# Token-mixing backbone on one core: first FFN part of two tiles in eight products, and a last FFN in eight products of 512 columns

### What does this kernel compute?

```python
def swiglu(h, w13, w2):
    gate, up = jnp.split(h @ w13, 2, axis=-1)
    return (jax.nn.silu(gate) * up) @ w2
...
h_lat = h_lat + 0.5 * m_lat[2] * swiglu(modulate(rms_norm(h_lat, norm_g[i, 0]), m_lat[0], m_lat[1]), ffn_w13[i, 0], ffn_w2[i, 0])
h_ctx = h_ctx + 0.5 * m_ctx[2] * swiglu(modulate(rms_norm(h_ctx, norm_g[i, 0]), m_ctx[0], m_ctx[1]), ffn_w13[i, 0], ffn_w2[i, 0])
...
if not last:
    h_ctx = h_ctx + 0.5 * m_ctx[8] * swiglu(modulate(rms_norm(h_ctx, norm_g[i, 2]), m_ctx[6], m_ctx[7]), ffn_w13[i, 1], ffn_w2[i, 1])
```

### What was edited?

The parts become 2, 4, 4, 4, 4 and 4 tiles. Both blocks of the first part are done in eight products over all 8 input tiles, with no sums. In the last FFN (512 tokens) every block is, with 512 columns in one product instead of twice 256. The token sums of the other FFNs move from GpSimd to VectorE, behind the second block's weight splits. The root of the token sums goes ahead of the first weights on ScalarE, and the low halves of these weights are made while TensorE spreads the root. The guests' place among loads and output products and the order of additions change with it. The core of the diff:

```diff
-        FF_PARTS = tuple((f0, min(4, NF - f0)) for f0 in range(0, NF, 4))
+        FF_PARTS = ((0, 2),) + tuple((f0, 4) for f0 in range(2, NF, 4))
...
+        def dve_rstd(dve, n, segs, meanwhile=None):
             first = segs[0][0] // P
             dve.wait_ge(rstd_ready, 4 * n + 1)
             nc.vector.reciprocal(tok_rms[:, first:], tok_rms[:, first:]).then_inc(rstd_ready, 1)
@@ -523,6 +523,8 @@
             shape = [P, T // P - first, P]
             nc.vector.tensor_tensor(rstd_diag[:, first:, :], bc(ident[:, :], 1, shape), bc(tok_rms[:, first:], 2, shape),
                                     ALU.mult).then_inc(rstd_ready, 1)
+            if meanwhile is not None:
+                meanwhile()
             dve.wait_ge(rstd_ready, 4 * n + 4)
...
+        def lone(n):
+            return n == 2 * DEPTH - 1
+
+        def whole(n, f):
+
+            return lone(n) or f < WHOLES
+
+        def pieces(n, f):
+            return KH if whole(n, f) else PIECES
...
+            def free(what):
+                earlier = load_first[LOADS * n + load_of[what] - 1] if n > 0 or load_of[what] > 0 else 0
+                if earlier > 0:
+                    sp.wait_ge(piece_used, earlier)
...
                 group(part, 0)
+                if part == 0:
+                    sp_ada_guest(sp, n, 0, 0)
                 group(part, 1)
                 sp_ada_guest(sp, n, part, 1)
...
             act_root(act, norm, segs)
+            for f in range(WHOLES):
+                for j in range(KH):
+                    act_piece(act, n, f, j)
...
+            def split_weights():
+                for j in range(KH):
+                    dve_piece(dve, n, 0, j)
+
+            dve_rstd(dve, norm, segs, split_weights)
...
+            for j in range(KH):
+                dve_piece(dve, n, 1, j)
...
+            def whole_block(first, m, b, arriving=False, joins=None):
+
+                if m is not None:
                     pe.wait_ge(hidden_ready, m - 1)
+
+                def product(g, k, first_k, last_k):
+                    place = 2 * (k // KH) + g
+                    c0 = k % KH * P
+                    w = [w_hi[:, KH * b + place, c0:c0 + P], w_lo[:, b, place, c0:c0 + P]]
+                    for q, (wo, xo) in enumerate(PASSES):
+                        if lone(n):
+                            mm = pe.matmul(PS[:, 4 * b + 2 * g, 0:SEQ], w[wo], lone_x(xo)[:, k, :],
+                                           start=(first_k and q == 0), stop=(last_k and q == 2))
+                            continue
+                        for s in range(2):
+                            mm = pe.matmul(PS[:, 4 * b + 2 * g + s, 0:half], w[wo], x_places(xo, n, k, half)[:, s, :],
+                                           start=(first_k and q == 0), stop=(last_k and q == 2))
+                    return mm
+
+                if arriving:
+                    pe.wait_ge(w_low_ready, first + KH)
+                    for at, k in enumerate(K_ORDER):
+                        pe.wait_ge(x_low_ready, SPLIT_X[norm] + at + 1)
+                        for g in range(2):
+                            mm = product(g, k, at == 0, at == KT - 1)
+                else:
+                    for g in range(2):
+                        for half_k in range(2):
+                            pe.wait_ge(w_low_ready, first + 2 * half_k + g + 1)
+                            if joins is not None and half_k == 0:
+                                pe.wait_ge(ffn_added, joins + KT - 1 + g)
+                            for k in range(KH * half_k, KH * half_k + KH):
+                                mm = product(g, k, k == 0, k == KT - 1)
+                mm.then_inc(piece_used, KH)
...
+                        if group == 0 and j < 2:
+                            pe.wait_ge(w_low_ready, start + j + 1)
+                            out(part, group, j, range(tiles - 1))
+                            if j == 1:
+                                pe.wait_ge(hidden_ready, m + tiles)
+                                for one in range(2):
+                                    out(part, group, one, (tiles - 1,)).then_inc(piece_used, 1)
+                            continue
...
+            def lone_window(f):
+                piece_done(f, KH)
+                sc.activation(hid_flat[:, tile_of(f), a:T], PS[:, 4 * (f % 2), 0:SEQ], ACT.Silu).then_inc(silu_ready, 1)
+                hidden_high(f, 1)
+                if f > 0:
+                    following(f, range(GROUP))
...
+            def sum_x():
+
+                left, right = slice(a, a + half), slice(a + half, T)
+                y0, y1 = xn_ffn[:, 0:KH, :], xn_ffn[:, KH:KT, :]
+                sums = combined_of[n, 0] - SUMMED_X
+                combine(x_sums[:, X_T1, :, 0:half], y0[:, :, right], y0[:, :, left], ALU.subtract)
+                combine(x3_raw[:, :, 0:half], y1[:, :, right], y0[:, :, right], ALU.subtract)
+                dve.wait_ge(combined, sums + 1)
+                combine(x_sums[:, X_T2, :, 0:half], y1[:, :, right], x_sums[:, X_T1, :, 0:half], ALU.subtract)
+                dve.wait_ge(combined, sums + 3)
+                combine(x_sums[:, X_T4, :, 0:half], y1[:, :, left], x_sums[:, X_T2, :, 0:half], ALU.subtract)
...
+            def lone_window(f):
+                gated(f, 1)
+                t = tile_of(f)
+                combine(hid_flat[:, FF_MAX + t, a:T], hid_flat[:, t, a:T], PS[:, 4 * (f % 2) + 2, 0:SEQ], ALU.mult)
+                hidden_low(f)
+                if f > 0:
+                    following(f, range(GROUP))
...
+                    sum_x()
+                    x_low(0, X_T2)
+                    x_low(1, X_T1)
+                    products(0)
+                    following(1, range(GROUP))
+                    x_low(2, X_T4)
+                    hidden_low(0)
+                    products(1)
+                    hidden_low(1)
```

More of the change, by code:

```diff
@@ new lines, in pieces, with count_ffn @@
+        def pieces(n, f):
+            return KH if whole(n, f) else PIECES
+        piece_of, load_of, part_of = {}, {}, {}
+        load_first, high_free, silus_of, combined_of = [], [], {}, {}
+        def count_ffn():
+            number, silus, sums, last_use = 0, 0, 0, {}
+            for n in range(2 * DEPTH):
+                sums += 0 if lone(n) else SUMMED_X
+                load = 0
+                for part, (f0, tiles) in enumerate(FF_PARTS):
+                    for what in [*range(f0, f0 + tiles), (part, 0), (part, 1)]:
+                        block = type(what) is int
+                        piece_of[n, what], load_of[what] = number, load
+                        load_first.append(number)
+                        if block:
+                            part_of[what] = part
+                            silus_of[n, what], combined_of[n, what] = silus, sums
+                            silus += 1 if lone(n) else 2 if whole(n, what) else 3
+                            sums += 1 if lone(n) else 2 if whole(n, what) else 9
+                        for j in range(pieces(n, what) if block else GROUP):
+                            high = high_place(n, what, j)
+                            high_free.append(last_use.get(high, -1) + 1)
+                            last_use[high] = number
+                            number += 1
+                        load += 1
@@ new lines, in high_place, with loaded, tile_of, next_load @@
+        def high_place(n, what, j):
+            if type(what) is int:
+                return KH * (what % 2) + j if whole(n, what) else j
+            return GROUP * what[1] + j
+        count_ffn()
+        def loaded(n, what):
+            return 64 * (LOADS // 2 * n + load_of[what] // 2 + 1)
+        def tile_of(f):
+            return f - FF_PARTS[part_of[f]][0]
+        def next_load(f):
+            part = part_of[f]
+            return f + 1 if f + 1 < sum(FF_PARTS[part]) else (part, 0)
@@ L639, in sp_ffn @@
             w2 = ffn_w2[layer, which].rearrange("(k p) f -> p k f", p=P)
+            def free(what):
+                earlier = load_first[LOADS * n + load_of[what] - 1] if n > 0 or load_of[what] > 0 else 0
+                if earlier > 0:
+                    sp.wait_ge(piece_used, earlier)
             def block(f):
[L642 to L649, removed]
+                b = load_of[f] % 2
+                free(f)
+                for place, (g, half) in zip((0, 1, 2, 3) if whole(n, f) else (GATE0, DIFF, GATE1, UP1),
+                                            ((0, 0), (1, 0), (0, 1), (1, 1))):
+                    dst = w_raw[:, b, place, :].rearrange("p (k c) -> p k c", k=KH)
+                    sp.dma_start(dst, w13[:, half * KH:(half + 1) * KH, g, f * P:(f + 1) * P]).then_inc(raw_landed[b], 16)
             def group(part, g):
                 f0, tiles = FF_PARTS[part]
[L653 to L657, removed]
+                b = load_of[part, g] % 2
+                free((part, g))
                 for j in range(GROUP):
                     k = GROUP * g + j
```

(234 more changed lines are left out.)

207 lines of the change are left out of this document (79 added, 128 removed).

### Where does the old version spend its time?

One profiled execution on the slowest core, in us unless ns is written; L12 is line 12 of the kernel. 1 busy time (PEld: TensorE's weight loads), 2 busy tenths in 40 slices (PEclk: granted clock), 3 DMA queues, 4 the chain that ended last, 5 costly groups with the idle time before them and its releaser, 6 DMA issues. The chain is left out here.

```text
span 4561.6 us, 110143 instructions
## 1 busy us (share of the span) xinstructions
PE 4129.8 (91%) x47245; PEld 3711.8 (81%) x47245; DVE 2499.6 (55%) x4364; ACT 1546.0 (34%) x2824; POOL 827.0 (18%) x915
## 2 busy tenths in 40 slices
PE   6999989999869998999989999998999599978887
PEld 4998877898659986899978999777888399957876
DVE  5555565454474344655656555564544744446656
ACT  4232243332342232433334233243332522234333
POOL 4221200330000100322113222102320001003231
PEclk8999999999879998999989999999999699998998
DMA  5333331001100011222223333321002000032222
GB/s 187 102 102 119 107 104 55 16 3 38 39 2 4 4 63 38 93 84 83 87 70 106 104 103 103 122 64 29 2 16 63 0 4 4 4 98 67 84 86 69
DMA packets 409104, 288.24 MB, mean 63 GB/s; under 512 B 13438, under 2 KB 366180, under 8 KB 408164
## 3 DMA queue, kind: packets, MB, share of 16 engines
q1 hardware_dynamic: 408676, 281.86, 20.1%
HBM read 270.27 MB, written 11.53 MB: 62 GB/s over the span
## 5 line engine op out<-in xcount | busy, mean ns | idle before, releaser
L842 PE MATMUL PS<-x_hi,w_hi 128*128 128x384 f32 (+1 forms) x2352 | 769.5, 327 | 69.4 <-DVE w_lo L741 26.0
L842 PE MATMUL PS<-x_lo,w_hi 128*128 128x384 f32 (+1 forms) x2352 | 766.0, 326 | 0.0
L842 PE MATMUL PS<-x_hi,w_lo 128*128 128x384 f32 (+1 forms) x2352 | 765.4, 325 | 0.0
L718 ACT ACTIVATE w_hi<-w_raw 128x512 fp32r<-128x512 f32 x780 | 430.2, 610 | 890.3 <-POOL w_raw L693 807.6
L741 DVE TENSOR_TENSOR w_lo<-w_raw,w_hi 128x512 fp32r<-128x512 f32 (+1 forms) x796 | 554.3, 734 | 201.3 <-ACT w_hi L718 197.8
L842 PEld LDWEIGHTS PS<-x_hi,w_hi 128*128 128x128 f32 x2352 | 454.1, 193 | 78.6 <-DVE w_lo L741 43.6
L842 PEld LDWEIGHTS PS<-x_lo,w_hi 128*128 128x128 f32 x2352 | 454.1, 193 | 0.6
L842 PEld LDWEIGHTS PS<-x_hi,w_lo 128*128 128x128 f32 x2352 | 454.0, 193 | 0.0
L688 POOL TENSOR_TENSOR w_raw<-w_raw 128x512 f32<-128x512 f32 x84 | 120.4, 1433 | 1804.6 <-DMA w_raw<-in_ffn_w_dram 1449.9
L1061 DVE SCALAR_TENSOR_TENSOR arena<-PS,mod,arena 128x256 f32<-128x256 f32 (+1 forms) x336 | 200.2, 631 | 345.9 <-PE PS L874 345.7
L991 DVE TENSOR_TENSOR hid_flat<-hid_flat,PS 128x384 f32<-128x384 f32 (+1 forms) x596 | 296.5, 515 | 151.2 <-PE PS L842 147.9
(11 more groups left out here) (355 smaller groups left out, 8127.4 us busy)
## 6 DMA issues: line engine op xcount, KB each, us to landing
w_raw<-in_ffn_w_dram SPq DMA_DIRECT2D x512, 256.0 KB, 3.9
arena<-in_ada_w_dram SPq DMA_DIRECT2D x120, 512.0 KB, 5.8
arena<-in_w_in_dram SPq DMA_DIRECT2D x64, 512.0 KB, 3.9
arena<-in_ada_w_dram SPq DMA_DIRECT2D x6, 2048.0 KB, 14.5
arena<-in_w_out_dram SPq DMA_DIRECT2D x16, 512.0 KB, 4.0
h_save<-arena SPq DMA_DIRECT2D x16, 384.0 KB, 3.2
arena<-h_save SPq DMA_DIRECT2D x2, 3072.0 KB, 15.5
w_raw<-in_ffn_w_dram SPq DMA_DIRECT2D x32, 128.0 KB, 2.3
```

The costliest lines, as they stand in the source:

```text
L718: nc.scalar.activation(w_hi[:, high, 0:size], w_raw[:, load % 2, j, 0:size], ACT.Copy).then_inc(w_high_ready, 1)
L842: mm = pe.matmul(PS[:, 4 * b + bank, 0:half], w[wo], x_split[xo][:, j, k, 0:half], start=(k == 0 and q == 0), stop=(k == KH - 1 and q == 2))
```

### What were the times without the change?

| What | Value |
|---|---|
| measured | 4565.33 us, median of 3 (4562.16 to 4567.01) |
| profiled execution | 4563.31 us, span 4561.6 us |
| TensorE busy | 4129.8 us (91%) |
| VectorE, ScalarE, GpSimd busy | 2499.6, 1546.0, 827.0 us |
| 400 us from 60 us on (first FFN) | TensorE busy 379.20 us, mean clock 0.97 |
| 410 us from 1820 us on (second FFN) | TensorE busy 397.61 us, mean clock 0.99 |
| 400 us from 2300 us on (third FFN) | TensorE busy 368.95 us, mean clock 0.97 |
| 440 us from 4100 us on (last FFN) | TensorE busy 374.12 us, mean clock 0.93 |
| GpSimd sum of weights (128x512) | 1433 ns |
| ScalarE high half, VectorE low half (128x512) | 610 ns, 734 ns |

### Faster or slower?

Run time stayed within half a per cent, up by 0.2%.

The changed kernel takes 4575.70 us (median of 12 runs, 4564.52 to 4579.78) against 4564.46 us of the kernel before in the same series: a ratio of 1.002, 95% interval 1.0012 to 1.0028. It is slower by some 11 us. The profiled execution has a span of 4573.8 us.

The account below looks back on a forecast made before the run. TensorE was taken to bound the kernel where the change acts. With 43 us less in the last FFN and about 12 us lost in the three larger FFNs, it predicted 4534 us, between 4504 and 4562 us.

Parts of the forecast that it names:

- the last FFN was forecast 43 us shorter: Last FFN: 359 us of products, some 10 us preamble, 7 us at half clock, about 20 us waits; 396 us expected.
- the three larger FFNs: FFNs over all tokens: 6 us more products, 24 us less waits, 17 us VectorE work, 30 us new waits; about 12 us lost.
- about 20 us of waits: Last FFN: waits left on TensorE once ScalarE no longer waits 152.3 us for GpSimd's sums of weights.
- the 7 us at half clock: Last FFN: time added for TensorE running at half clock, 7 us within the expected 396 us.
- The product time: Last FFN: 22 x 10.9 + 528 x 0.2265 = 359 us of TensorE products in the eight-product form.
- The new waits at the end of the two-tile part: Larger FFNs: half the time to prepare the next block, behind 2 MB of guest weights; 10 us each, 30 us.
- VectorE's token sums and their low halves: Larger FFNs, first part: VectorE makes the sums and their splits, estimated 17 us from 734 ns for 512 elements.
- the token-sum waits: Three larger FFNs: TensorE's waits on the token sums, 15.3 us, were to go.
- The root ahead of the weights: Three larger FFNs: taking the root before the weights on ScalarE gives back perhaps 3 us each.
- The way to the other side: Large FFNs' starts stall 25 us each, clock loss included, and the last FFN keeps half its waits: 4585 us; slower: chance 0.08.

### Why was the prediction wrong?

The forecast was 4534 us, 31 us less; the kernel became 11 us slower. Two errors partly cancelled in this sum: the last FFN was forecast 43 us shorter and became 46 us longer, and the three larger FFNs were forecast 12 us longer and became 34 us shorter. The main cause is the order of instructions on ScalarE and VectorE in the last FFN. With only that order changed, the next block's weight splits ahead of the current block's results, the same kernel took 4466.7 us instead of 4575.7, and the last FFN 383.4 us instead of 489.2.

**The step that failed: "about 20 us of waits" in the last FFN.** The prediction took away ScalarE's 152.3 us of waiting for GpSimd's sums of weights and set the remaining waits of TensorE at 20 us; the order in which the new code queues the work does not appear in it. A seven-product block gives partial results all along, and the old code puts the next block's splits between them. An eight-product block, as it is coded here, signals everything at its end, and the new code queues the next splits behind silu, product and hidden split. (The gate's sum is complete after the first 24 of the 48 products; a signal at that point was not tried.) TensorE then stood for 3.4 us ahead of nearly every block and first output group: 0.60 + 0.69 + 0.63 us for the results and 0.6 and 0.7 us for the high and the low half of the next weights, with the gaps between them. That is 71.7 us in 21 waits. Of the FFN's forecast terms the products held (359 us); the waits behind its start were 78 us instead of 20, and the longer steps 44 us instead of the 7 us at half clock. The Trainium skill, on its page "PSUM — Partial Sum Buffer", section "Engine vs sequencer instructions", says that the queues of ScalarE and VectorE are strictly first in, first out; the trace agrees, with ScalarE idle for 13.19 us ahead of a silu while the next weights lay ready behind it for some 12 us of these.

**The waits cost more than their length.** By the steps of the timeline the last FFN of 443 us before was made of 343 us of products at full-clock steps, 65 us of waits and 30 us of longer steps; the changed one of 489 us has 359, 82 and 44; with the splits first its 383 us have 359, 12 and 9. (The rest is mainly the products of the root.) Longer steps are nearly all those at the lower of the two clock levels: from 4148.0 to 4152.8 us the granted clock was 0.50 and 512 columns stepped by 0.43 us, from 4154 to 4160 us it was 1.00 and they stepped by 0.23 us. They come behind waits, and without the waits the mean granted clock of the FFN rose from 0.92 to 0.98. So 106 us came back for 70 us of waits. The Trainium skill, on its page "TensorE: Matmul & The Clock Gate", section "Wait — 56ns, not 53.3ns?", gives steps of 426.7 ns at 1.2 GHz and 215.7 ns at 2.4 GHz for 512 columns; the first agrees with the 0.43 us here, the second is some 11 ns below the 0.2265 us of these products.

**What was right there.** The product time: 359 us were forecast for 22 blocks of 48 products of 512 columns and the output products, and the timeline gives 359. The seven-product form needs less product time (343 us) but lost more to waits: with the last FFN alone put back into seven products that FFN took 439.8 us (the kernel 4519.5 us), against 383.4 us for eight products in the better order.

**The three larger FFNs: +12 us forecast, -34 us measured (9.9, 10.1, 13.8).** The new waits at the end of the two-tile part are there, but smaller than the 10 us each that were forecast: 1.3 us behind the additions and 3.2 us at the turn of the guests' rows in the first FFN, 6.9 us behind the additions in the second, 0.9 us of the one and 3.0 us of the other in the third, 15 us in sum instead of 30. (Another 1.8 us in each lie in front of the guests' products all through the FFN.) The prediction had no time of its own for the 2 MB of guest weights; their four loads landed a median 5.2 us after they were issued. VectorE's token sums and their low halves, estimated at 17 us, were eight instructions of about 1.75 us, 14 us, and all but the last ran while TensorE was busy with the two eight-product blocks. (The 734 ns of that estimate are a mean of two sizes; the size named with it took 747 ns.) And a gain was missed altogether: the first two output products of a part now leave out the last hidden tile until its low half is ready, and that wait fell from 5.7 us in the first FFN (six times) to 1.4 us. With the token-sum waits (5.1 us), a wait for weights in the first seven-product block (2.9 us) and the root's wait (4.6 to 1.6 us) gone or shorter, TensorE's listed waits in the first FFN fell from 25.0 to 14.6 us, while the FFN became 9.9 us shorter. How the gain splits among the part order, the token sums and the output order was not tried piece by piece, so the causes here are read from the waits and not shown by runs.

**The root ahead of the weights** was forecast at 3 us an FFN, and the wait ahead of the root's spread did fall by that much (4.6 to 1.6 us in the first FFN). With the first weights split ahead of the root again and all else as changed, the kernel took 4579.2 us instead of 4575.7, inside the spread, and that wait came back only to 3.3 us. So the root's place by itself gives less than the fall of the wait suggests; what gives the rest stays open.

**The way to the other side** named stalls at the start of the larger FFNs first and half of the old waits in the last. The first did not come, and in the last FFN the waits were not halved but grew (65 to 82 us). That its 4585 us, whose sum it does not give, lie near the measured time is luck.

### What carries over to other kernels?

When a change makes an engine deliver its results in one piece instead of in several, look again at what stands behind these results in the queues of the engines that take them: work for the next step that waits for nothing of this one belongs ahead of the wait. A wait that a change removes is a gain only if the next thing in that queue can run; read the queue order of the new code line by line and add up the chain from the last result to the next first product. Two opposite moves of 34 and 46 us can look like a change of 0.2%: cut the span at the stages before calling a change useless.

### What was not expected of the hardware?

Waits of nearly the same length did not always have the same price. Of the 21 waits of 3.2 to 3.5 us for low halves in the last FFN after the change, 7 had the longer step from the first product behind them (the one at 4164.76 us above is such a one), in 10 it set in only after 2 to 6 products, and behind 4 no product was slow. What sets these apart no run here shows. TensorE's timeline after the change shows one of the 10:

```profile
4237.63 0.50 PE L808 MATMUL PS<-x_hi,w_hi 128*128 128x512 f32 x1 [3.40 <-DVE w_lo L744]
4237.97 0.39 PE L808 MATMUL PS<-x_lo,w_hi 128*128 128x512 f32 x1
4238.20 0.40 PE L808 MATMUL PS<-x_hi,w_lo 128*128 128x512 f32 x1
4238.43 0.47 PE L808 MATMUL PS<-x_hi,w_hi 128*128 128x512 f32 x1
4238.69 0.63 PE L808 MATMUL PS<-x_lo,w_hi 128*128 128x512 f32 x1
4239.12 0.63 PE L808 MATMUL PS<-x_hi,w_lo 128*128 128x512 f32 x1
```

The steps behind the wait are 0.34, 0.23, 0.23 and 0.26 us, then 0.43 us.

The fetch is also faster in bursts than the mean rates of the profile's page suggest. In the first FFN after the change, from 100 to 138 us, in 40 slices:

```profile
GB/s 261 35 0 0 0 0 0 0 0 55 259 230 8 0 0 0 0 147 326 401 405 412 380 325 194 321 258 156 16 190 382 395 373 397 377 349 302 288 229 20
```

Slices of about 1 us reach 412 GB/s while the weights of guests and then of a block are fetched, where the whole stretch shows a mean of 187 GB/s. This may be why the guests held the next block up less than forecast; no run tried it.
